# Two weight groups interleaved behind three norm boundaries, with early block loads and left sums, in a two-layer hybrid encoder

## The chip, the cores and the metric

The kernel runs on one core of a Trainium2 chip. The metric is the device time of one execution in microseconds; lower is better.

## What is computed

Two encoder layers on `x` of 256 tokens by 2048 features, all float32. Each layer adds a normed mixer output and a normed feed-forward output to the residual:

```python
for layer in range(DEPTH):                      # 2
    h = rms_norm(x, norm_mix_pre[layer])
    m = even_mixer(h, ...) if layer % 2 == 0 else diff_attention_mixer(h, ...)
    x = x + rms_norm(m, norm_mix_post[layer])
    h = rms_norm(x, norm_ffn_pre[layer])
    f = (silu(h @ w_gate) * (h @ w_up)) @ w_down
    x = x + rms_norm(f, norm_ffn_post[layer])
```

`even_mixer` is one input projection, a gated linear recurrence beside dilated attention, and an output projection. `diff_attention_mixer` projects to q, k and v, has two softmax maps per head, an RMSNorm per head, and an output projection. The feed-forward width is 5632, eleven groups of 512 columns.

## The kernel before, in words

**Units.** The work of TensorE (PE) is cut into units `u`: a weight block of 512 rows by 512 columns against the 256 tokens. A unit has two halves, `t` 0 and 1, of 128 tokens. To keep float32 precision a weight is split: ScalarE writes its high half (`hi`, L909, tile `w_hi`), VectorE the rest (`lo`, L1499, `w_lo`). A product is three passes of four matmuls: high by high, high operand by low weight, low operand by high weight (`product`, L1241). `w_hi` has four buffers, `w_lo` three, so `hi(u)` waits for unit `u - 4` and `lo(u)` for `u - 3`. Weights land in `raw0` to `raw2`; inside the feed-forward blocks `gx` and `queries` serve as `raw3` and `raw4`. SP issues every weight load, in one queue in program order, and each waits for the `lo` (or `form`) that frees its buffer.

**Order.** Each engine runs the same task list from `make_plan` and takes from it what is its own. Mixers are laid out by rules (`mixer_slots`, `run`). The four boundaries are different: the list is written out by hand in `boundary` (three of them) and `last_boundary`. A boundary is where the last output units of a sub-layer (`s0` to `s3`, one per 512 output columns `c`) meet the first units of the next. Per chunk `c` and half `t` it does: `add` (VectorE, L1579, bank to `yacc`), `y_square` (ScalarE), `y_gain` (GpSimd L1887 or VectorE L1571, times the norm's gain), `rms_y(t)` (VectorE statistic, then a pow on GpSimd, L1879), `update` (VectorE L1562, into the residual `xs`), `turn` (PE transposes `xs`, L1264; ScalarE writes `h_hi`, L955, VectorE `h_lo`, L1537), and `square` with `rms_x` for the next norm. That norm's scale is applied to the products' output, so products can start before it is known.

**Head and blocks.** The first feed-forward column group is the head: four `gate` units, then four `up` units. Then come ten blocks (`Body`). A block forms a product of 2 by 2 quarters with seven smaller multiplications, P1 to P7 (`single`, L1254), from sums of weight blocks (`form`, L1512 and on) and sums of operand quarters, the left sums S1 to S4. The left sums are computed once per layer by eight GpSimd instructions (`left_sums`, L1980 to L1996), then split like weights (ScalarE L1118, VectorE L1528). The first block goes P1, P5, the turn of the head's output (`gate_up`, VectorE L1773, writes `tok`; PE transposes it), P3, P6 and so on. P1 needs weight `g0`; P5 needs `u0 - g0` and S1; P3 needs `u1` and S4.

**Loads of the first block.** Before, SP issues `u1`, `u0`, `g0` after all head loads and behind the gains of the next norm.

## Time and profile before

| | |
|---|---|
| median of 3 runs | 2232.82 us (2232.05 to 2232.86) |
| profiled execution | 2234.35 us, span 2232.6 us |
| PE busy | 2202.4 us, 99% |
| VectorE (DVE) busy | 1688.6 us, 76% |
| ScalarE (ACT) busy | 1176.9 us, 53% |
| GpSimd (POOL) busy | 309.9 us, 14% |
| weight loads by SP | 414.29 MB, 53.0% of 16 DMA engines |

Busy time of PE says where it waits, not how well it is fed; an engine beside it can be full in one stretch and idle in the next, so shares are to be read by stretch.

### The profile page before, as it was taken

The numbers are of one execution on the slowest core, as the hardware profiler recorded it, in microseconds if no ns is written. First come the engines' busy times: TensorE is split into PE (matmuls) and PEld (weight loads), VectorE is DVE, ScalarE is ACT, GpSimd is POOL, SyncE is SP. The second block draws the span as 40 slices with busy tenths as digits, with TensorE's granted clock in tenths as the row PEclk, the third lists the DMA queues.
The fourth block names the chain that finished last, engine by engine and source line by source line (L and its number), as shares of the span: only waits on it lengthen the run. The fifth ranks groups of instructions, "written<-read, shape, count | busy, mean of one in ns | idle before, by whom it ended". The sixth has DMA issues, their size and how long they took to land.

```text
span 2232.6 us, 26301 instructions
## 1 busy us (share of the span) xinstructions
PE 2202.4 (99%) x10011; PEld 1812.0 (81%) x10011; DVE 1688.6 (76%) x1680; ACT 1176.9 (53%) x1330; POOL 309.9 (14%) x253
## 2 busy tenths in 40 slices
PE   8999999999999999999999999999999999999998
PEld 6888888788888888888787888787788888888886
DVE  5587467788888888888746555777888888888886
ACT  6677545545554444454655555546454444444543
POOL 0851001200000000000121001003000000000001
PEclk9999999999999999999999999999999999999999
DMA  8545444466564445664564545455565445565543
GB/s 306 184 162 172 167 132 151 170 226 226 189 225 174 172 171 205 222 226 152 177 214 137 170 151 169 170 169 191 196 219 186 173 171 204 208 226 204 211 170 113
DMA packets 213883, 416.52 MB, mean 187 GB/s; under 512 B 12328, under 2 KB 14976, under 8 KB 213248
## 3 DMA queue, kind: packets, MB, share of 16 engines
q1 hardware_dynamic: 213040, 414.29, 53.0%
q8 instruction: 81, 1.33, 0.2%
q10 hardware_dynamic: 720, 0.56, 0.1%
q14 instruction: 42, 0.34, 0.0%
HBM read 412.73 MB, written 2.10 MB: 186 GB/s over the span
## 4 chain that ended last, share of the span: by engine, by line
PE 92%; DVE 3%; DMA 2%; issue 1%; ACT 1%; SPq 1%; ACTq 0%; POOLq 0%; POOL 0%; DVEq 0%
PE acc L1241 69%; PE acc L1254 12%; PE tp L1264 2%; PE sc L1254 2%; PE pv L1254 2%; DMA raw<-in_ffn_w_gate 1%; PE sc L1344 1%; DVE w_lo L1499 1%; PE pv L1373 1%; PE sc L1340 1%; DMA raw<-in_ev_w_in 1%; PE pv L1368 1%; ACT w_hi L909 0%; DMA yacc<-in_x_T 0%; PE sc L1323 0%
## 5 line engine op out<-in xcount | busy, mean ns | idle before, releaser
L909 ACT ACTIVATE w_hi<-raw 128x2048 fp32r<-128x2048 f32 x321 | 612.9, 1915 | 454.8 <-DVE raw L1512 93.4
L1499 DVE TENSOR_TENSOR w_lo<-raw,w_hi 128x2048 fp32r<-128x2048 f32 x321 | 735.8, 2303 | 134.8 <-ACT w_hi L909 92.3
L1241 PE MATMUL acc<-w_hi,h_hi 128*128 128x512 f32 x1576 | 431.5, 396 | 4.4 <-ACT h_hi L955 2.7
L1241 PE MATMUL acc<-w_hi,h_lo 128*128 128x512 f32 x1576 | 423.3, 390 | 1.6 <-DVE h_lo L1537 1.4
L1241 PE MATMUL acc<-w_lo,h_hi 128*128 128x512 f32 x1576 | 422.6, 390 | 1.1 <-DVE w_lo L1499 1.1
L1241 PEld LDWEIGHTS acc<-w_hi,h_lo 128*128 128x128 f32 x1576 | 295.9, 188 | 64.9 <-DVE h_lo L1537 2.7
L1241 PEld LDWEIGHTS acc<-w_lo,h_hi 128*128 128x128 f32 x1576 | 296.0, 188 | 64.1 <-DVE w_lo L1499 1.6
L1241 PEld LDWEIGHTS acc<-w_hi,h_hi 128*128 128x128 f32 x1576 | 291.1, 188 | 64.6 <-issue 6.7
L1241 PE MATMUL acc<-w_hi,y_hi 128*128 128x512 f32 x832 | 224.5, 392 | 0.7 <-ACT y_hi L1113 0.7
L1241 PE MATMUL acc<-w_lo,y_hi 128*128 128x512 f32 x832 | 222.6, 389 | 0.0
L1241 PE MATMUL acc<-w_hi,y_lo 128*128 128x512 f32 x832 | 222.5, 389 | 0.0
L2002 POOL TENSOR_TENSOR probT<-probT,rgx 128x512 f32<-128x512 f32 x20 | 40.8, 2040 | 1143.0 <-ACT rgx L1148 1143.0
L1579 DVE TENSOR_TENSOR yacc<-acc,yacc 128x512 f32<-128x512 f32 x208 | 138.7, 686 | 76.0 <-PE acc L1241 76.0
L1241 PEld LDWEIGHTS acc<-w_lo,y_hi 128*128 128x128 f32 x832 | 156.2, 188 | 32.7
L1241 PEld LDWEIGHTS acc<-w_hi,y_lo 128*128 128x128 f32 x832 | 156.2, 188 | 32.5
L1241 PEld LDWEIGHTS acc<-w_hi,y_hi 128*128 128x128 f32 x832 | 155.1, 188 | 32.9 <-issue 1.6
L909 ACT ACTIVATE w_hi<-queries 128x2048 fp32r<-128x2048 f32 x60 | 115.0, 1916 | 122.3 <-DVE queries L1512 34.6
L909 ACT ACTIVATE w_hi<-gx 128x2048 fp32r<-128x2048 f32 x60 | 114.9, 1916 | 121.4 <-DVE gx L1512 34.7
L1499 DVE TENSOR_TENSOR w_lo<-gx,w_hi 128x2048 fp32r<-128x2048 f32 x60 | 137.2, 2286 | 17.1 <-ACT w_hi L909 17.1
L1499 DVE TENSOR_TENSOR w_lo<-queries,w_hi 128x2048 fp32r<-128x2048 f32 x60 | 137.2, 2286 | 16.1 <-ACT w_hi L909 16.1
L1254 PE MATMUL acc<-w_hi,lefts 128*128 128x512 f32 x320 | 88.6, 399 | 0.0
L1016 ACT ACTIVATE probT<-tp 128x256 f32<-128x256 f32 (+1 forms) x48 | 22.0, 457 | 114.6 <-PE pv L1373 65.0
(250 smaller groups left out, 2315.6 us busy)
## 6 DMA issues: line engine op xcount, KB each, us to landing
raw<-in_ffn_w_gate SPq DMA_DIRECT2D x56, 1024.0 KB, 5.3
raw<-in_ffn_w_up SPq DMA_DIRECT2D x56, 1024.0 KB, 6.7
raw<-in_ffn_w_down SPq DMA_DIRECT2D x56, 1024.0 KB, 10.3
raw<-in_od_w_in SPq DMA_DIRECT2D x48, 1024.0 KB, 5.1
raw<-in_ev_w_in SPq DMA_DIRECT2D x37, 1024.0 KB, 5.2
raw<-in_ev_w_out SPq DMA_DIRECT2D x16, 1024.0 KB, 5.1
gx<-in_ffn_w_up SPq DMA_DIRECT2D x16, 1024.0 KB, 7.0
queries<-in_ffn_w_up SPq DMA_DIRECT2D x16, 1024.0 KB, 7.2
```

What stands on the lines that cost most here:

```text
L909: act.activation(w_hi[u % HI][:, :, :], raw[place.buf][:, :, :], ACT.Copy).then_inc(hi_done, 1)
L1016: act.activation(flat_pt[:, 0:cols], flat_tp[:, 0:cols], ACT.Copy).then_inc(tp_free[task.e % 2], 1)
L1241: mm = pe.matmul(acc[n % 2][t][:, :], operand(lhs, a, k, t), w[:, k, :], start=first and k == 0 and j == 0, stop=last and k == KT - 1 and ...
L1254: mm = pe.matmul(bank, a[:, k, :], w[:, k, :], start=start and k == 0 and j == 0, stop=stop and k == KT - 1 and j == 2)
L1264: ins = pe.transpose(dst, src, ident[:, :])
L1340: mm = pe.matmul(sc[:, t, :], q[:, kt, t * P:(t + 1) * P], k[:, kt, task.i % 2, :], start=True, stop=True)
L1344: mm = pe.matmul(sc[:, :, :].rearrange("p m t -> p (m t)"), q[:, kt, t * P:(t + 1) * P], k[:, kt, :, :].rearrange("p m t -> p (m t)"), sta ...
L1368: mm = pe.matmul(pv[:, 0, t * HD:(t + 1) * HD], probT[:, j, t * P:(t + 1) * P], v[:, j, task.i * HD:(task.i + 1) * HD], start=j == 0, stop ...
L1373: mm = pe.matmul(pv[:, 0, 0:CV], flat_pt[:, j * P:(j + 1) * P], v[:, j, hd * CV:(hd + 1) * CV], start=j == 0, stop=j == 1)
L1499: dve.tensor_tensor(w_lo[u % LO][:, :, :], raw[plan.place[u].buf][:, :, :], w_hi[u % HI][:, :, :].bitcast(F32), ALU.subtract).then_inc(lo_ ...
L1579: dve.tensor_tensor(y, a, y, ALU.add).then_inc(acc_free[n % 2][t], 1)
L2002: pool.tensor_tensor(spare[1], spare[1], spare[3], ALU.add).then_inc(spread, 1)
```

## The change

1. The list of `boundary` is rewritten. Behind it six units follow instead of four, and they belong to two column groups that alternate by chunk: `gate` and `up` at the heads, q and v of group 0 in the odd mixer. The heads of attention group 0 start two slots later there.
2. P1 of a layer's first block runs ahead of the head's last `up` unit (`first_product`).
3. `left_sums` stands in the middle of the boundary, ahead of the pow of `rms_x`, not in the head's end. S1 and S3 are split one unit earlier, S2 and S4 ahead of `gate_up`.
4. `g0` and `u0` of the first block are loaded into `gx` and `queries` in the middle of the boundary (`early_load`).
5. A load takes the buffer that is released first, not the one longest in use.

```diff
-KEYS_SLOT = ((20, 31), (4,))
+KEYS_SLOT = ((20, 31), (6,))
+EARLY = ("g0", "u0")
...
+        if self.first:
+            self.u["P1"] = u - 1
...
+def loads_of(body):
+    return tuple(name for name in LOADS if not (body.first and name in EARLY))
...
-        order = [(w, g, 4 * i + g) for g in range(4) for i, w in enumerate("qkv")]
+        columns = {"q": 0, "k": 4, "v": 8}
+        order = [(w, g, columns[w] + g) for g in range(4) for w in ("qkv" if g else "qvk")]
...
+    if layer == 1:
+        starts[0] = evacs["k", 0].s + 3
...
     for i, s in enumerate(slots):
-        last = len(slots) - 1 - i
+        if i == len(slots) - 1:
+            tasks.append(Task("first_product", src=body))
         tasks += half(s, 0)
...
-        if last == 1:
-            tasks += [Task("form", src=body, what="P5"), hi(body.base + 1), lo(body.base + 1)]
-        if last == 0:
-            tasks += [left("S1"), left("S3")]
+        if i == len(slots) - 2:
+            tasks += [Task("form", src=body, what="P5"), left("S1"), left("S3"), hi(body.u["P5"])]
+        if i == len(slots) - 1:
+            tasks += [lo(body.u["P5"]), left("S2"), left("S4")]
         tasks += half(s, 1) + s.post
-    return tasks + [left("S2"), left("S4")]
+    return tasks
...
-    e, f, g, h = after
+    a0, a1, a2, a3, a4, a5 = after
...
+def with_left_sums(tasks, b, layer, body):
+    ready = max(i for i, task in enumerate(tasks)
+                if task.kind == "y_gain" and task.what == "pool" or task.kind == "T" and task.g == 1 and task.t == 1)
+    early = [Task("early_load", src=body, what=name) for name in EARLY]
+    return tasks[:ready + 1] + [Task("left_sums", b, layer)] + early + tasks[ready + 1:]
...
         head = [plan.slot(w, kg, n, kg == 0, kg == NC - 1, layer=layer)
-                for w, n in (("gate", n_gate), ("up", n_up)) for kg in range(NC)]
+                for kg in range(NC) for w, n in (("gate", n_gate), ("up", n_up))]
+        head[-1].u += 1
...
-        n_start = NC if before else 2 * NC
+        n_start = 2 * NC - 2 if before else 2 * NC
...
-        buf = min(buffers, key=lambda i: age[i])
+        buf = min(buffers, key=lambda i: max((when for _, _, when in free[i]), default=-1))
...
+                elif task.kind == "early_load":
+                    if task.what == EARLY[0]:
+                        sp.wait_ge(s_done, plan.heads_of[task.src.layer])
+                    block_load(task.src, task.what)
```

What it does to the engines' lists, first on PE at the end of the first head. Here `acc10` and `acc11` are the banks of the `up` group, `sc` is P1, `pv` is P5, and the transposes of `tok` are the turn. Before:

```order
L1241 MATMUL acc10<-w_hi3,h_lo 128x512 x4
L1241 MATMUL acc11<-w_hi3,h_hi 128x512 x4
L1241 MATMUL acc11<-w_lo0,h_hi 128x512 x4
L1241 MATMUL acc11<-w_hi3,h_lo 128x512 x4
L1254 MATMUL sc<-w_hi0,h_hi 128x512 x4
L1254 MATMUL sc<-w_lo1,h_hi 128x512 x4
L1254 MATMUL sc<-w_hi0,h_lo 128x512 x4
L1254 MATMUL pv<-w_hi1,y_hi 128x512 x4
L1254 MATMUL pv<-w_lo2,y_hi 128x512 x4
L1254 MATMUL pv<-w_hi1,y_lo 128x512 x4
L1264 MATMUL tp0<-ident,tok 128x128 x4
L1264 MATMUL tp1<-ident,tok 128x128 x4
```

And of the changed kernel:

```order
L1276 MATMUL sc<-w_hi3,h_hi 128x512 x4
L1276 MATMUL sc<-w_lo0,h_hi 128x512 x4
L1276 MATMUL sc<-w_hi3,h_lo 128x512 x4
L1263 MATMUL acc10<-w_hi0,h_hi 128x512 x4
L1263 MATMUL acc10<-w_lo1,h_hi 128x512 x4
L1263 MATMUL acc10<-w_hi0,h_lo 128x512 x4
L1263 MATMUL acc11<-w_hi0,h_hi 128x512 x4
L1263 MATMUL acc11<-w_lo1,h_hi 128x512 x4
L1263 MATMUL acc11<-w_hi0,h_lo 128x512 x4
L1276 MATMUL pv<-w_hi1,y_hi 128x512 x4
L1276 MATMUL pv<-w_lo2,y_hi 128x512 x4
L1276 MATMUL pv<-w_hi1,y_lo 128x512 x4
```

P1 (`sc`) has moved ahead of the last `up` unit; P5 follows that unit directly.

On VectorE at the same place, `raw1<-queries,raw1` is the form of P5, the `y_lo` and `lefts` rows are the low halves of the left sums, `tok` is `gate_up`, and the row behind it is the form of P6. Before:

```order
L1499 TENSOR_TENSOR w_lo1<-raw1,w_hi0 128x2048
L1512 TENSOR_TENSOR raw1<-queries,raw1 128x2048
L1499 TENSOR_TENSOR w_lo2<-raw1,w_hi1 128x2048
L1528 TENSOR_TENSOR y_lo<-prob,y_hi 128x4x128
L1528 TENSOR_TENSOR lefts<-rgx,lefts 128x512
L1773 SCALAR_TENSOR_TENSOR tok<-acc10,small,stage 128x512
L1773 SCALAR_TENSOR_TENSOR tok<-acc11,small,stage 128x512
L1528 TENSOR_TENSOR y_lo<-rgx,y_hi 128x4x128
L1528 TENSOR_TENSOR lefts<-probT,lefts 128x512
L1514 TENSOR_TENSOR raw1<-gx,raw1 128x2048
L1499 TENSOR_TENSOR w_lo0<-gx,w_hi2 128x2048
L1499 TENSOR_TENSOR w_lo1<-raw1,w_hi3 128x2048
```

And of the changed kernel, where the form of P5 is `gx<-queries,gx`:

```order
L1527 TENSOR_TENSOR w_lo1<-raw0,w_hi0 128x2048
L1540 TENSOR_TENSOR gx<-queries,gx 128x2048
L1556 TENSOR_TENSOR y_lo<-prob,y_hi 128x4x128
L1556 TENSOR_TENSOR lefts<-rgx,lefts 128x512
L1527 TENSOR_TENSOR w_lo2<-gx,w_hi1 128x2048
L1556 TENSOR_TENSOR y_lo<-rgx,y_hi 128x4x128
L1556 TENSOR_TENSOR lefts<-probT,lefts 128x512
L1801 SCALAR_TENSOR_TENSOR tok<-acc10,small,stage 128x512
L1801 SCALAR_TENSOR_TENSOR tok<-acc11,small,stage 128x512
L1542 TENSOR_TENSOR gx<-raw1,gx 128x2048
L1527 TENSOR_TENSOR w_lo0<-raw1,w_hi2 128x2048
L1527 TENSOR_TENSOR w_lo1<-gx,w_hi3 128x2048
```

All four left sums now stand ahead of `gate_up`; the form of P6 and the low halves of P3 and P6 stand behind it as before.

On PE in the first boundary, around the first transpose of `xs`. Before:

```order
L1241 MATMUL acc11<-w_hi3,h_hi 128x512 x4
L1241 MATMUL acc11<-w_lo1,h_hi 128x512 x4
L1241 MATMUL acc11<-w_hi3,h_lo 128x512 x4
L1264 MATMUL tp0<-ident,xs 128x128 x2
L1264 MATMUL sc<-ident,xs 128x128 x2
L1264 MATMUL tp1<-ident,xs 128x128 x2
L1264 MATMUL pv<-ident,xs 128x128 x2
L1241 MATMUL acc00<-w_hi0,h_hi 128x512 x4
L1241 MATMUL acc00<-w_lo2,h_hi 128x512 x4
```

And of the changed kernel:

```order
L1263 MATMUL acc11<-w_hi3,h_hi 128x512 x4
L1292 MATMUL tp0<-ident,xs 128x128 x2
L1292 MATMUL sc<-ident,xs 128x128 x2
L1263 MATMUL acc11<-w_lo1,h_hi 128x512 x4
L1263 MATMUL acc11<-w_hi3,h_lo 128x512 x4
L1263 MATMUL acc00<-w_hi0,h_hi 128x512 x4
L1263 MATMUL acc00<-w_lo2,h_hi 128x512 x4
L1263 MATMUL acc00<-w_hi0,h_lo 128x512 x4
L1292 MATMUL tp1<-ident,xs 128x128 x2
L1292 MATMUL pv<-ident,xs 128x128 x2
L1263 MATMUL acc10<-w_hi1,h_hi 128x512 x4
L1263 MATMUL acc10<-w_lo0,h_hi 128x512 x4
```

The transpose of chunk 0 stands behind the first pass of the last output unit's half instead of behind all of it, that of chunk 1 behind the first `gate` half, and an `up` half (`acc10`) follows before chunk 1 is used.

## Rows read from the trace of the kernel before

**Rows 1.** The page's first part: busy time, share of the span and instructions.

```profile
PE 2202.4 (99%) x10011; PEld 1812.0 (81%) x10011; DVE 1688.6 (76%) x1680; ACT 1176.9 (53%) x1330; POOL 309.9 (14%) x253
```

**Rows 2.** Waits of PE, its two largest: us in total, times, longest us.

```profile
engine line waited for: us in total, times, longest us
PE acc L1254 <- DVE w_lo L1499: 5.4, 2, 2.7
PE pv L1254 <- DVE y_lo L1528: 3.7, 2, 2.6
```

**Rows 3.** Windows: length, busy us (and instructions) of each engine, PEclk, DMA share, GB/s.

```profile
360.00:380.00 20.00, 19.11 (x89) 15.77 (x88) 14.41 (x16) 9.83 (x20) 6.18 (x5) 1.00 0.48 158
380.00:400.00 20.00, 19.51 (x97) 15.73 (x96) 18.60 (x42) 16.34 (x41) 2.38 (x2) 1.00 0.35 110
420.00:440.00 20.00, 14.94 (x69) 11.81 (x67) 14.76 (x11) 9.73 (x9) 1.40 (x2) 1.00 0.24 88
500.00:520.00 20.00, 20.00 (x89) 16.43 (x88) 19.83 (x10) 12.57 (x9) 0.00 (x0) 1.00 0.29 93
1080.00:1100.00 20.00, 18.65 (x85) 15.01 (x84) 17.57 (x27) 13.01 (x27) 8.54 (x6) 1.00 0.49 156
...
1560.00:1580.00 20.00, 16.13 (x69) 12.82 (x68) 20.00 (x15) 11.21 (x9) 0.00 (x0) 0.91 0.16 52
```

**Rows 4.** Timeline of PE, first head to first block: start, us, instruction [idle before].

```profile
427.24 1.07 PE L1254 MATMUL sc<-w_hi,h_hi 128*128 128x512 f32 x4
...
432.68 1.19 PE L1254 MATMUL pv<-w_hi,y_hi 128*128 128x512 f32 x4 [2.56 <-DVE y_lo L1528]
...
436.33 1.18 PE L1254 MATMUL acc<-w_hi,lefts 128*128 128x512 f32 x4
440.21 1.20 PE L1254 MATMUL acc<-w_lo,lefts 128*128 128x512 f32 x4 [2.70 <-DVE w_lo L1499]
...
442.19 1.08 PE L1254 MATMUL acc<-w_hi,y_hi 128*128 128x512 f32 x4
```

**Rows 5.** The same at the second head, and a window with its granted clock.

```profile
1561.41 1.20 PE L1254 MATMUL pv<-w_hi,y_hi 128*128 128x512 f32 x4 [1.16 <-DVE y_lo L1528]
...
1568.94 2.08 PE L1254 MATMUL acc<-w_lo,lefts 128*128 128x512 f32 x4 [2.71 <-DVE w_lo L1499]
...
1572.23 1.09 PE L1254 MATMUL acc<-w_hi,y_hi 128*128 128x512 f32 x4
...
1570.00:1575.00 5.00, 5.00 (x20) 4.05 (x19) 5.00 (x3) 3.69 (x5) 0.00 (x0) 0.81 0.00 0
```

**Rows 6.** The chain's transfer, then ScalarE and VectorE, at the first head's end.

```profile
407.00 14.28 DMA raw<-in_ffn_w_gate
...
421.31 1.92 ACT L909 ACTIVATE w_hi<-raw 128x2048 fp32r<-128x2048 f32 x1 [10.00 <-DMA raw<-in_ffn_w_gate]
...
437.87 2.28 DVE L1499 TENSOR_TENSOR w_lo<-gx,w_hi 128x2048 fp32r<-128x2048 f32 x1
```

**Rows 7.** Timeline of VectorE, first boundary.

```profile
370.54 2.29 DVE L1499 TENSOR_TENSOR w_lo<-raw,w_hi 128x2048 fp32r<-128x2048 f32 x1
...
375.98 1.41 DVE L1562 SCALAR_TENSOR_TENSOR xs<-yacc,small,xs 128x512 f32<-128x512 f32 x2
377.31 3.38 DVE L1499 TENSOR_TENSOR w_lo<-raw,w_hi 128x2048 fp32r<-128x2048 f32 x1
...
381.20 0.59 DVE L1537 SCALAR_TENSOR_TENSOR h_lo<-tp,pre,h_hi 128x128 fp32r<-128x128 f32 x2
...
385.01 0.69 DVE L1571 TENSOR_TENSOR yacc<-yacc,gq 128x512 f32<-128x512 f32 x1
```

**Rows 8.** Timeline of GpSimd, first boundary and left sums.

```profile
376.96 4.87 POOL L1887 TENSOR_TENSOR yacc<-yacc,gq 128x512 f32<-128x512 f32 x2 [1.43 <-ACT junk L925]
...
410.29 1.29 POOL L1980 TENSOR_TENSOR prob<-h_hi,h_lo 128x512 f32<-128x512 f32 x1
411.66 3.22 POOL L1987 TENSOR_TENSOR prob<-prob,probT 128x512 f32<-128x512 f32 x1
```

More of the change, by code:

```diff
@@ L176, in put @@
         return task
-    if layer == 0:
-        for kg in range(NC):
-            for _, g, cb in order[:2]:
-                slots.append(plan.slot(w_in, kg, plan.n + g, kg == 0, kg == NC - 1, cb=cb, region="h", layer=layer))
-        plan.n += 2
+    for kg in range(NC):
+        for i, (_, _, cb) in enumerate(order[:2]):
+            slots.append(plan.slot(w_in, kg, plan.n + i, kg == 0, kg == NC - 1, cb=cb, region="h", layer=layer))
+    plan.n += 2
     for i, (what, g, cb) in enumerate(order):
-        if layer == 0 and i < 2:
+        if i < 2:
             s = len(slots) - 2 + i
@@ new lines, in boundary @@
+    tasks += [y_gain(1, 0, "dve"), lo(u + 4), add(s2, 0)] + half(s3, 0, [y_square(s0, 0)], [y_gain(0, 0, "dve")])
+    tasks += [y_square(s2, 0), add(s3, 0), y_square(s3, 0), y_gain(2, 0), rms_y(0)] + half(s2, 1, [], [add(s1, 1)])
+    tasks += [y_square(s0, 1), update(0, 0), add(s2, 1), hi(u + 6), lo(u + 5)]
+    tasks += half(s3, 1, [turn(0, 0), y_square(s1, 1)])
+    tasks += [add(s3, 1), update(1, 0), y_gain(0, 1, "dve"), y_gain(1, 1), y_square(s2, 1), y_square(s3, 1), rms_y(1), update(0, 1)]
@@ L471, in make_plan @@
         plan.n += 6 * NF
-        n_start = NC if before else 2 * NC
-        start = boundary(2 * layer, before, slots[:NC]) if before else first_boundary(slots[:n_start])
-        tasks = (start + run(slots[n_start:-NC]) + boundary(2 * layer + 1, slots[-NC:], head[:NC]) + head_end(head[NC:], bodies[0]))
+        n_start = 2 * NC - 2 if before else 2 * NC
+        start = boundary(2 * layer, before, slots[:n_start]) if before else first_boundary(slots[:n_start])
+        tasks = (start + run(slots[n_start:-NC]) + with_left_sums(boundary(2 * layer + 1, slots[-NC:], head[:-2]), 2 * layer + 1, layer, bodies[0]) + head_end(head[-2:], bodies[0]))
         number(plan, tasks)
@@ L1257, in single, with rows, first_product @@
                 mm.then_inc(unit_done, 1)
+            def rows(kg, t):
+                return [b[:, kg * KT:(kg + 1) * KT, t * P:(t + 1) * P] for b in (h_hi, h_lo)]
+            def first_product(body):
+                single(body.u["P1"], product1, *rows(0, 0), True, True)
             def transposes(e, pieces):
@@ L1387, in down_operand @@
                     transposes(e + t, quarter(e + t, tok, t))
-                def rows(kg, t):
-                    return [b[:, kg * KT:(kg + 1) * KT, t * P:(t + 1) * P] for b in (h_hi, h_lo)]
                 def open_bank(body, name, column, t):
@@ L1960, in task_of @@
                     zero_keys(task)
-                elif task.kind == "sums" and task.what == LEFT[0]:
+                elif task.kind == "left_sums":
                     left_sums(task.b, task.layer)
```

86 lines of the change are left out of this document (40 added, 46 removed).

## The prediction

> **What bounds the kernel now.** I read the page first: PE is busy 99% of the span, VectorE 76% [rows 1]. So only time in which PE waits, or runs at the lower clock, can be had, and the question is where it lies. The waits of PE name its releasers; the two largest are the low half of a weight (`w_lo`, L1499) and the low half of a left sum (`y_lo`, L1528) [rows 2]. The windows then place them. A stretch inside the blocks has PE at 20.00 of 20 us [rows 3], though VectorE is at 19.83 there: blocks can give nothing. PE falls short by 0.89 + 0.49 = 1.38 us at the first boundary that the change rewrites, 1.35 at the second (the third repeats it, 1.34), by 5.06 us in 420:440, and by 3.87 us in 1560:1580 [rows 3].
>
> The order in time shows what the large ones are. At the first head's end PE waits 2.56 us ahead of P5 and 2.70 us in the middle of P3 [rows 4], 5.26 together (0.20 lies past 440). At the second it waits 1.16 and 2.71, and then the granted clock is 0.81 in 1570:1575 [rows 5], a mean between its levels of 1.2 and 2.4 GHz, after 3.87 us of waits. From 1568.94 to the next product's start at 1572.23 are 3.29 us, against 1.98 at full clock (440.21 to 442.19) [rows 4, 5]: 1.3 us lost. All that the change can reach is thus 1.38 + 1.35 + 1.34 + 5.26 + 3.87 + 1.3 = 14.5 us.
>
> Why P5 waits: ScalarE was idle 10.00 us for `g0`, P1's weight, and behind it a low half, a form, a low half and the left sums follow one another [rows 6]. That load was issued last of a burst that could start only behind the head's last weights.
>
> **The change part by part.** PE, VectorE and ScalarE do the same products, transposes, halves and updates. On VectorE only the gains go from 4 to 6 per boundary (2 x 0.69 us, 385.01 in [rows 7]); GpSimd has 2 fewer.
>
> *Early loads, buffers.* `g0` and `u0` go to `gx` and `queries`, which nothing holds. SP is past the load of unit 59 once unit 56's low half is done, which was at 372.83 before (370.54 + 2.29) [rows 7] and comes no later now, and then issues them: some 30 us before P1's high half. The 14.28 us wait for the transfer [rows 6] goes. In the blocks every buffer is freed no later than before, and PE does not wait there: 0.
>
> *P1 ahead of the last head unit, sums earlier.* P1 (3 passes of 0.91 us, 427.24 and on [rows 4]) only trades places with work of the same length, but `form P5`, its high and low half and S1 now have the last up unit (5.45 us) as cover. P5's wait (2.56, 1.16) goes to 0. Behind it a chain is left. VectorE does the last `gate_up`, then forms P6, then lowers P3, in this order; the last head product gates the first. From that product's end E, `gate_up` takes 0.1 + 0.7 (as long as a gain of its size), the low half 2.28 (to 440.15, where P3 went on) [rows 6] and the form, of the same size, 2.2: E + 5.3. PE has P5, the turn and P3's first pass in between, 432.68 to about 437.24, or 4.56 us [rows 4]. So 0.75 us of P3's 2.70 remain, twice 0.75 = 1.5.
>
> *Boundaries.* The first transpose needs `update(0,0)`. It stood behind the last `t` 1 product's end; now it stands behind the first third of it, and `update(0,0)` is ready by about 375.8 (375.98 began it before [rows 7]) for 376.0. I carried VectorE's list forward by the durations of [rows 7] (update 0.70, gain 0.69, four operand lows 1.1, weight low 2.28, add 0.69), starting at 355.9 for unit 52. PE comes to seven points with a margin under 0.4 us, and I get these waits: 0.1 for unit 55's bank, 0.3 for `update(1,0)`, 0.1 for `update(0,1)`, 0.3 for the low half of chunk 1, and 0.5 for chunk 2 and for unit 60's low half together. That is 1.3 us at a head boundary. The second boundary has no left sums, and I take 0.6. A margin missed by 0.1 us costs 0.1, so the bounds are 0 (all met) and, above, the rival of the sums.
>
> *The sums on GpSimd.* This is the unknown. Before they ran at 407 to 421, where VectorE did little. Now eight instructions run among VectorE's densest work, six of them as early as chunk 1's second half allows. A gain on GpSimd issued at 376.96 took 4.87 us for two where one alone takes 1.28, and the `w_lo` beside it 3.38 instead of 2.28: one stood while the other ran [rows 7, 8]. The sum beside a `w_lo` took 3.22 instead of 1.29 [rows 8]. So an instruction of GpSimd costs VectorE between 0 (it fell in a gap) and 1.28 us. I take two of the five that lie ahead of unit 60's low half as blocking, in part, since VectorE has 2 us free at 397, and they are in the 1.3 above. Later ones don't matter: PE asks for unit 63's low half at 421, and VectorE has it by about 416.5. The Trainium skill (SBUF — State Buffer, Who interferes with whom) says that a VectorE instruction with two SBUF inputs and a GpSimd one that reads SBUF exclude each other, and the second blocks fully. The rows agree; by that rule alone, with none in a gap, the sum would be that of the third case below.
>
> *Odd mixer.* q and v of group 0 interleave, and its heads start two slots later; their transposes still come a slot before the next group's values. Neither of the waits in [rows 2] lies there. I take 0, and 1 us as the bound.
>
> *Clock.* With 0.75 us of wait in place of 3.87 the fall goes, since the 1.4 us waits of the boundaries had none (1.00 in [rows 3]). The Trainium skill (TensorE: Matmul & The Clock Gate, What's actually happening) has the throttle follow recent business, and the fall in [rows 5] is of that kind; but the first head, with 5.26 us, had none.
>
> **Sum.** 14.5 less what remains, 1.3 + 1.3 + 0.6 + 1.5 = 4.7: a gain of 9.8 us. The profiled execution took 2234.35 us (span 2232.6, 1.75 outside it), 1.5 above the median of the runs. 2234.35 - 9.8 = 2224.6; against the median 2232.82 it is **2223.0**.
>
> **Rivals.** (1) *All margins are met*: 3.2 us more, 2219.8. For it: the boundaries of before show waits of 0.9 and 0.5 only, with VectorE 93% busy. Against: six margins in a row. (2) *The sums block VectorE each time*: three more of the five at 1.28 less 1.2 of slack is 2.6 a head, 5.2 in all: 2228.2. For it [rows 8], against it the gap at 397. (3) *The wait only moves*: the high half of S3, `silu` or the last sums come late on ScalarE or GpSimd (pow of the statistic stands behind the sums now), so `gate_up`, form P6 and P3 follow. Each us past E is a us of PE, and at 3.9 a head the change is worth nothing: 2231. For it: before, P5's lateness came by just this sort of queue. Against: the sums have over 10 us of room. (4) *Slower*: the gain on GpSimd and the five sums, six instructions, all delay work that PE is about to ask for, 6 x 1.28 = 7.7, with the boundary's own 0.8, P3's 0.75 and a fall of the clock of 1.3: 10.5 us a head where before lost 6.6. Twice 3.9, less 0.75 at the second boundary, is +7.1: 2239.9. It decides from the point at which four of six reach PE in full. Against it: PE is ahead of no low half by less than 0.3 us at more than a few places, and GpSimd waits too. That the change doesn't do what it says would need SP to hold the early loads back, but it stands behind a wait that is over by 369.
>
> **Chances.** My forecast (2220.5 to 2226) 0.55; (1) 0.12; (2), to 2231, 0.20; (3) 0.05; (4) 0.08. 0.2% is 4.5 us, about what a measurement of this kernel can tell from no change, so the line is at 2228.4. Half of (2) lies beyond it. Faster 0.55 + 0.12 + 0.10 = 0.77, same 0.10 + 0.05 = 0.15, slower 0.08. The range takes (1) and three quarters of (2): 2219 to 2229.5; the forecast's own is 2220.5 to 2226.
>
> **What would show it.** In the profile after: no wait ahead of P5, ScalarE without the 10 us for `in_ffn_w_gate`, one wait of about 0.75 us on `w_lo` in P3 at each head; waits on `h_lo`, `xs` and `w_lo` of 1 to 1.5 us in a head boundary, and about half at the second; granted clock 1.00 behind both heads; blocks with PE at 20.00 as before. Wrong it would be by a `w_lo` in the boundary over 3 us long beside a sum, with PE waiting for it, by a P3 wait over 2 us, or by new waits of PE in group 0 of the odd mixer.

## The result and the profile after

The changed kernel takes 2218.41 us (median of 4 runs, 2217.9 to 2219.6) against 2232.84 for the kernel before beside it: ratio 0.9936, 95% interval 0.9924 to 0.9948. It is faster by 14.4 us. The forecast was 2223.0 in a range from 2219.0, so the gain is 4.6 us larger than forecast and the time lies 0.6 us under the range. Repeated unchanged, the kernel gave 2219.56 and 2217.90.

First the page's busy times of after, to be held against [rows 1]:

```profile
PE 2199.2 (99%) x10011; PEld 1810.1 (82%) x10011; DVE 1692.9 (76%) x1686; ACT 1173.1 (53%) x1330; POOL 304.2 (14%) x247
```

They say little, since work was only moved. PE's waits (total, times, longest) say more; the two groups of [rows 2] have gone down to one:

```profile
PE acc L1263 <- ACT h_hi L903: 3.8, 1, 3.8
PE acc L1225 <- POOL gq L1996: 1.5, 1, 1.5
PE acc L1276 <- DVE w_lo L1527: 1.4, 2, 0.7
```

The first two lie in the start-up (at 32.10 and 1.47 us). The third is P3's low half, twice 0.71 us, where 2.70 and 2.71 stood in [rows 4, 5]. The windows of PE alone (length, busy and instructions, granted clock, DMA share, GB/s) show the places of [rows 3]: no wait at 360 to 400, where 0.89 and 0.49 stood, none at the second boundary, none at the third (20.00 in 1480:1500 and in 1500:1520, not printed), and the 0.71 alone at the heads (the second head now lies in 1540:1560):

```profile
360.00:380.00 20.00, 20.00 (x93) 1.00 0.79 272
380.00:400.00 20.00, 20.00 (x97) 1.00 0.39 131
400.00:420.00 20.00, 20.00 (x94) 1.00 0.72 258
420.00:440.00 20.00, 19.29 (x90) 1.00 0.13 42
...
1080.00:1100.00 20.00, 20.00 (x96) 1.00 0.36 122
...
1540.00:1560.00 20.00, 19.29 (x89) 1.00 0.15 52
```

**A clock that leaves the start-up out.** PE transposes `stage` in fixed places of the program, and nothing ahead of the first two of them is changed. I take the second as a landmark (some expectations below call it the first; another stands 9.05 us ahead of it). In before and in after it begins at:

```profile
64.03 1.03 PE L1264 MATMUL tp<-ident,stage 128*128 128x128 f32 x8
```
```profile
61.92 1.03 PE L1292 MATMUL tp<-ident,stage 128*128 128x128 f32 x8
```

In after's second and third profile it begins at 62.20 and 60.77. The second alone would not have ruled out that the change shortens the start (my rival was 61.9 within 0.3); the third does. The three profiles of after have spans of 2217.0, 2217.3 and 2216.0 us. Less these starts that is 2155.08, 2155.10 and 2155.23: from there to the end this kernel repeats within 0.15 us, and what varies is the start, by 1.4 us here and from 60.4 to 64.3 us over all profiles. Before has 2232.6 - 64.03 = 2168.57. I use this remainder below as **R**. It resolves 0.5 us where the granted clock stays at 1.00 but for the last 20 us, as in after. Where it falls behind a wait, as in before, b1, a1, a2, a4, b2, c3 and f1, a fall costs 1.2 to 1.7 us and need not come in each execution, and each of these kernels has one profile only. Its three parts, cut at the first transposes of `tok` at each head:

| kernel | R | to the first head | to the second | to the end |
|---|---|---|---|---|
| before | 2168.57 | 371.51 | 1128.73 | 668.33 |
| after | 2155.08 | 367.20 | 1122.79 | 665.09 |

The change is worth 13.49 us of R: 4.31, 5.94 and 3.24. The listed waits that went are 1.38 + 2.56 = 3.94 in the first part, 1.35 + 1.34 + 1.16 + (2.70 - 0.71) = 5.84 in the second, and 2.71 - 0.71 = 2.00 in the third. That leaves 0.37, 0.10, and 1.24, which by difference is the lower clock of [rows 5], put at 1.3. The other 0.9 of the medians' 14.4 is not in R. The start-up varies by more than that, so it is the likely place, but executions without a profile don't show it.

### The profile page after: what moved, and what is told of

The parts are those of the page before. It is cut to its first block, busy times and chain, and to the rows that moved or that the text cites. A ratio compares the mean times of both kernels' runs of the same rounds, so it can differ in the third digit from the quotient of the medians.

```text
span 2217.0 us, 26301 instructions
## 1 busy us (share of the span) xinstructions
PE 2199.2 (99%) x10011; PEld 1810.1 (82%) x10011; DVE 1692.9 (76%) x1686; ACT 1173.1 (53%) x1330; POOL 304.2 (14%) x247
## 4 chain that ended last, share of the span: by engine, by line
PE 97%; DVE 1%; DMA 1%; issue 0%; ACT 0%; SPq 0%; POOLq 0%; POOL 0%; DVEq 0%; ACTq 0%
PE acc L1263 73%; PE acc L1276 12%; PE tp L1292 2%; PE sc L1276 2%; PE pv L1276 2%; PE sc L1374 1%; DMA raw<-in_ev_w_in 1%; PE pv L1403 1%; PE sc L1370 1%; PE pv L1398 1%; PE sc L1353 0%; PE pv L1353 0%; DVE w_lo L1527 0%; SPq L789 0%; PE pv L1292 0%
## 5 line engine op out<-in xcount | busy, mean ns | idle before, releaser
L1527 DVE TENSOR_TENSOR w_lo<-raw,w_hi 128x2048 fp32r<-128x2048 f32 x301 | 689.5, 2304 | 57.7 <-PE acc L1263 40.8
L931 ACT ACTIVATE w_hi<-raw 128x2048 fp32r<-128x2048 f32 x301 | 572.9, 1911 | 152.4 <-PE acc L1263 105.9
L1263 PEld LDWEIGHTS acc<-w_hi,h_lo 128*128 128x128 f32 x1576 | 295.6, 188 | 61.9
L931 ACT ACTIVATE w_hi<-gx 128x2048 fp32r<-128x2048 f32 x70 | 134.4, 1920 | 221.0 <-DVE gx L1540 83.8
L931 ACT ACTIVATE w_hi<-queries 128x2048 fp32r<-128x2048 f32 x70 | 134.4, 1920 | 220.4 <-DVE queries L1540 83.9
L1527 DVE TENSOR_TENSOR w_lo<-gx,w_hi 128x2048 fp32r<-128x2048 f32 x70 | 160.0, 2286 | 7.9 <-ACT w_hi L931 7.9
L1527 DVE TENSOR_TENSOR w_lo<-queries,w_hi 128x2048 fp32r<-128x2048 f32 x70 | 160.0, 2286 | 7.9 <-ACT w_hi L931 7.9
L1840 DVE TENSOR_TENSOR prob<-acc,prob 128x512 f32<-128x512 f32 x20 | 13.8, 692 | 100.3 <-PE acc L1263 100.3
```

Of the source, the lines that this page charges most:

```text
L931: act.activation(w_hi[u % HI][:, :, :], raw[place.buf][:, :, :], ACT.Copy).then_inc(hi_done, 1)
L1263: mm = pe.matmul(acc[n % 2][t][:, :], operand(lhs, a, k, t), w[:, k, :], start=first and k == 0 and j == 0, stop=last and k == KT - 1 and ...
L1527: dve.tensor_tensor(w_lo[u % LO][:, :, :], raw[plan.place[u].buf][:, :, :], w_hi[u % HI][:, :, :].bitcast(F32), ALU.subtract).then_inc(lo_ ...
L1840: dve.tensor_tensor(out, acc[n % 2][t][:, :], other, ALU.add).then_inc(acc_free[n % 2][t], 1)
```

## The experiments

**The parts one at a time.** The table names four edits: the boundaries, the place where GpSimd forms the left sums, the place of P1, and the loads of `g0` and `u0`. These loads have three states. "Old" is that of before: behind the gains of the next norm, `g0` last. "Early" is that of the changed kernel, in the middle of the boundary. "Late" is a third one: behind the load of the last head unit, but with `g0` first, ahead of the gains, into its own buffer `gx`.

| run | boundaries | sums | P1 | its loads | median us | R less R of before |
|---|---|---|---|---|---|---|
| before | old | late | late | old | 2232.8 | 0 |
| b1 | new | late | late | old | 2250.2 | +16.4 |
| e2 | old | late | early | early | 2222.9 | -9.0 |
| f1 | old | early | late | late | 2226.4 | -5.2 |
| b2 | old | early | early | early | 2228.9 | -3.0 |
| a2 | new | late | early | early | 2230.5 | -0.2 |
| e1 | new | early | late | late | 2218.3 | -13.0 |
| a1 | new | early | early | late | 2227.3 | -5.6 |
| a3 | new | early | late | early | 2218.2 | -13.7 |
| after | new | early | early | early | 2218.4 | -13.5 |

Intervals of the ratio to before: b1 1.0062 to 1.0092, e2 0.9942 to 0.9971, f1 0.9964 to 0.9983, b2 0.9975 to 0.9994, a2 0.998 to 1.0, a1 0.997 to 0.999, e1 0.9923 to 0.9952, a3 0.9921 to 0.9951. The effects do not add up. The cleanest reading is from the four rows with P1 and its loads early. With late sums the new boundaries cost 8.8 us (e2, a2); with early sums they bring 10.5 (b2, after). Early sums cost 6.0 us in the old boundaries (e2, b2) and bring 13.3 in the new ones (a2, after). The medians say the same (7.6, 10.5, 6.0 and 12.1), though a2 and b2 each hold a fall of the clock.

**Boundaries alone** (b1): the changed kernel with every other edit undone, the loads too.

```diff
-        if i == len(slots) - 1:
-            tasks.append(Task("first_product", src=body))
...
-    return tasks[:ready + 1] + [Task("left_sums", b, layer)] + early + tasks[ready + 1:]
+    return tasks
```

> The kernel before with the new order of the three boundaries alone (chunks interleaved); P1, loads, sums and the choice of buffers as before. My theory: the waits of the boundaries (1.38, 1.35 and 1.34 us) go to 0 as in the changed kernel, those at the two heads (5.26 and 3.87, and 1.3 of lower clock) stay: 2232.8 less 4.1 is 2228.7, range 2227.5 to 2230. Rival, that the boundary's time is only moved to the head, because the load of P1's weight and the sums come no earlier while PE does: 2232.8, with PE's wait ahead of P5 longer by 1.4 at the first head.

Measured: 2250.2, slower than before by 17.4. Neither theory had that. The boundaries' waits did go (20.00 in 360:400), and this came up at the head. On PE (start, duration, instruction, idle before):

```profile
436.31 2.07 PE L1274 MATMUL pv<-w_hi,y_hi 128*128 128x512 f32 x4 [7.50 <-DVE y_lo L1554]
...
444.95 1.80 PE L1274 MATMUL acc<-w_hi,lefts 128*128 128x512 f32 x4 [2.21 <-ACT w_hi L929]
448.19 2.07 PE L1274 MATMUL acc<-w_lo,lefts 128*128 128x512 f32 x4 [1.44 <-DVE w_lo L1525]
```

On ScalarE and GpSimd one sees why:

```profile
420.02 1.92 ACT L929 ACTIVATE w_hi<-raw 128x2048 fp32r<-128x2048 f32 x1 [8.39 <-DMA raw<-in_ffn_w_gate]
421.84 0.61 ACT L945 ACTIVATE junk<-xs 128x512 bf16<-128x512 f32 x1
...
423.33 0.63 ACT L945 ACTIVATE junk<-xs 128x512 bf16<-128x512 f32 x1
...
424.53 2.69 POOL L1905 TENSOR_TENSOR small<-small 128x2 f32<-128x2 f32 x1 [41.70 <-DVE small L1578]
...
431.29 3.19 POOL L2013 TENSOR_TENSOR prob<-prob,probT 128x512 f32<-128x512 f32 x1
```

The interleaved list puts the last squares of the row norm (`junk`) behind the high half of P1's weight. In before they ended at 404.37, ahead of it. Here ScalarE stood 8.39 us for that weight's transfer with three squares behind it; the pow began at 424.53 in place of 404.85, and the left sums, behind the pow, ended 20 us later. P5 waited for them. The granted clock then fell to 0.79 in 420:440 and 0.78 in 440:460, which is part of the loss. In a2 below, with late sums too but `g0` loaded early, the sums end at 430.3 and not at 442.3, so the old load is part of the cause.

**Sums late** (a2).

```diff
-    return tasks[:ready + 1] + [Task("left_sums", b, layer)] + early + tasks[ready + 1:]
+    return tasks[:ready + 1] + early + tasks[ready + 1:] + [Task("left_sums", b, layer)]
```

> The changed kernel, but GpSimd forms the left sums behind the pow of rms_x, as before the change. If the early sums are a part of the gain, they now start at about 412 to 414, VectorE and ScalarE lower S3 some 6 us later, silu and gate_up follow, and PE waits ahead of P3 or in it for 2 to 4 us per head: 2222 to 2226. Rival, that the early sums only cost (GpSimd beside VectorE's weight halves, 3.38 and 3.31 us instead of 2.28 in the changed kernel): PE's two waits of 0.71 us stay as they are or go, 2217 to 2218.4.

Measured: 2230.5, 12 us slower than after; R + 13.3 (below, "R +" and "R -" are against after). With P1's weight there in time the pow still came at 412.44 and the sums ended at 430.3. PE waited 1.41, 1.09 and 2.81 us at the first head and as much at the second, with a granted clock of 0.95 (440:460) and 0.91 (1560:1580) behind them. That early sums belong to the new boundaries is shown; I had the sign, and 3.6 to 7.6 of the 12 us.

**Loads late** (a1), and **both late** (e1: a1 and a3 together).

```diff
+        if i == len(slots) - 1:
+            tasks += [Task("early_load", src=body, what=name) for name in EARLY]
...
-    early = [Task("early_load", src=body, what=name) for name in EARLY]
-    return tasks[:ready + 1] + [Task("left_sums", b, layer)] + early + tasks[ready + 1:]
+    return tasks[:ready + 1] + [Task("left_sums", b, layer)] + tasks[ready + 1:]
```

> The changed kernel, but the loads of g0 and u0 stand on SP's queue behind the load of the last head unit and no longer in the middle of the boundary. If the 14.28 us wait of before for g0 was removed by the early issue, SP can issue them only at about 405.6 (where the changed kernel issues its next load), in a burst; at the 7.6 to 12.8 us that such loads took the weight lands at 413 to 418, and ScalarE wants it at 417.7: P1's first product comes 0 to 1.5 us late per head, 2218.4 to 2221.4. Rival, that gx and queries as buffers (nothing holds them) are what matters and not the place of the issue: 2218.4, no wait in PE's list. Rival, that the early issue is the heart of the change: PE waits 2.5 us or more at both heads, 2223.5 or more.

> The changed kernel with the early loads behind the last head unit's load and P1 behind the last head unit's products: both edits undone that cost +8.9 us and -0.2 us one at a time. If ScalarE's and VectorE's queues are what was held in the first of them (the high half of P1's weight, 8.39 us late, stood ahead of everything up to the sums' halves and the form P5), P1 behind the last head unit lets that high half stand later in the queue but it waits for the same transfer: 2225 to 2229, as with the loads alone. Rival, that P1's early place is what makes the late load dear: 2220 to 2222, PE's waits under 2 us per head. Rival, that P1's place gives the loads less cover: 2231 or more.

Measured: 2227.3 and 2218.3. For a1 the third case's time came (2223.5 or more), with waits of 0.24, 0.62 and 2.82 us at the first head, 0.30 and 2.81 at the second, and a clock of 0.91 in 420:440. All three cases for e1 missed. In a1 my margin of 0 to 1.5 us was for P1 alone; what counted was the queue behind it. ScalarE in a1, then in e1:

```profile
410.72 1.92 ACT L932 ACTIVATE w_hi<-gx 128x2048 fp32r<-128x2048 f32 x1 [8.39 <-DMA gx<-in_ffn_w_gate]
```
```profile
406.56 1.92 ACT L927 ACTIVATE w_hi<-raw 128x2048 fp32r<-128x2048 f32 x1 [4.86 <-DMA raw<-in_ffn_w_up]
...
409.99 1.94 ACT L927 ACTIVATE w_hi<-gx 128x2048 fp32r<-128x2048 f32 x1
```

In a1 P1 stands ahead of the last unit but its load behind that unit's: ScalarE waits for the second transfer of the burst while the first lies there, and everything behind is some 4 us later. In e1 use and issue have one order, and at 409.99 the weight needs no wait. So the early loads are what P1's early place needs; with P1 late they bring 0.7 us of R over the late ones (a3 against e1). Neither run has the old loads: here SP issues `g0` at 402.13 and 401.50, ahead of the gains and of `u1`, and in before last, from 407.00 on. What that alone brings in the new boundaries, no run tests.

**P1 late** (a3).

```diff
-        if self.first:
-            self.u["P1"] = u - 1
```

> The changed kernel, but P1 stands behind the last head unit's products again, as before the change. My theory: form P5, its two halves and S1 lose their cover of one up unit (5.45 us). P1's end to P5's high half is form 2.2 plus high half 1.9 plus what is in the way, against P1's three passes only, so PE waits 1.5 to 3 us ahead of P5 at both heads and the 0.71 us in P3 may go: 2220 to 2223. Rival, that the early loads alone took the wait away: 2218.4 within 1 us.

Measured: 2218.2, R - 0.2. The rival holds: P5's wait did not return. ScalarE takes `g0` at 411.93 without a wait, and P5's halves need no cover. That the early sums are needed for this is not tested.

**Buffers alone** (a4).

> The kernel before with one edit: a load takes the buffer that is released earliest instead of the one next by age. My theory: PE waits for no transfer in the blocks and P1's load still stands last in its burst: 2232.8 within 1.5 us. Rival, that the burst ahead of P1's weight starts earlier by this alone (ScalarE's 10.00 us of idle shrink): 2230 or less.

Measured: 2232.1, ratio 0.9989 to 1.0007, 0.45 us of R more than before. No change, as forecast, and ScalarE's 10.00 us of idle time stay. But the profile isn't that of before: behind a wait of 2.62 us ahead of P5 at the first head (before: 2.56) the clock fell to 0.91 in 420:440, where before has 1.00 [rows 3], and P3 waited 1.09 in place of 2.70. The three parts differ by +1.65, -1.39 and +0.19. One profile of a kernel whose clock can fall is good to 1.5 us in a part.

**The old boundaries with the rest** (b2), **its sums late** (e2), **early sums with P1 and its loads late** (f1).

> The complement of the boundaries alone: boundaries, unit order and odd mixer of before, with P1 early, early loads, early sums and buffers by earliest release. My theory: waits of the boundaries stay at 1.38, 1.35 and 1.34 us, those at the heads go to 0.71 each and the lower clock goes: 5.26 + 3.87 + 1.3 - 1.42 = 9.0 less than 2232.8, 2223.8, range 2222.5 to 2225.5; with the boundaries alone the two gains add up to the whole. Rival, that the two parts overlap (each takes the same wait away): the sum of both gains is over 15 us; or that each needs the other: under 12.

> The kernel with the old boundaries and all the rest of the change (2228.9 us), but with the left sums behind the pow of rms_x. If GpSimd's sums are what makes VectorE late in the old order (a wait of 2.15 us for a chunk's low half at 394.81, and low halves of a weight of 3.38 us beside them), that wait goes back to the 0.5 us of before at both heads, 3.3 us in all, and the heads' end gets worse if the sums come too late there. In the old order rms_x stands ahead of the last head unit's work, so I expect the heads to wait 1 to 3 us each: 2227 to 2232. Rival, that the 2.15 us come from the new place of P1's and the loads' tasks in the list and not from the sums: the wait stays at 2.15.

> The last corner: boundaries of before and early sums, with P1 and its loads late. Without the early sums this corner is the kernel before (2232.4), with P1 and the loads early it was 2228.9. If the waits of before at the heads came from the sums standing behind what ScalarE held up for P1's weight (my theory by now), the early sums take them away as the early loads do: no wait ahead of P5, under 1 us in P3, and the 2.15 us at 394.8 for a chunk's low half come in: 2228.9 within 1.5. Rival, that ScalarE's 10.00 us behind the burst hold form P5 and its halves anyway: PE still waits 2.56 and 2.70 us and the boundary's 2.15 come on top: 2235 or more.

Measured: 2228.9, 2222.9 and 2226.4. b2 missed its range by 3.4 us, and its last rival came: together the gains of b1 and b2 are under 12. In e2 P1 and its loads alone take R down by 9.04 us; I had 9.0 from the rows (5.26 + 3.87 + 1.3 - 1.42), and there that sum holds. For e2 itself I had expected waits of 1 to 3 us a head and 2227 or more; PE waits 0.89 in P3 at each head and not at all ahead of P5.

f1 came out 1.0 us under its range: the 2.15 us wait is there, and PE waits for nothing at either head (20.00 in 420:440 and in 1560:1580). It would be wrong to credit the early sums with that. f1 also has `g0` first of its burst and splits S1 and S3 ahead of P5's halves. SP issues `g0` at 404.88, and ScalarE waits 2.18 us for it:

```profile
413.83 1.92 ACT L926 ACTIVATE w_hi<-gx 128x2048 fp32r<-128x2048 f32 x1 [2.18 <-DMA gx<-in_ffn_w_gate]
```

By the landmark that is 416.67 on the clock of before, where it was 421.31 with 10.00 us of waiting [rows 6]. And in before the sums were not what P5 lacked. GpSimd had S1 (`prob`) ready at 411.66 + 3.22 = 414.88 [rows 8], and ScalarE split it only at 429.61, behind P5's high half, which waited for the form and so for `g0`:

```profile
427.79 1.92 ACT L909 ACTIVATE w_hi<-raw 128x2048 fp32r<-128x2048 f32 x1 [4.56 <-DVE raw L1512]
429.61 0.61 ACT L1118 ACTIVATE y_hi<-prob 128x512 fp32r<-128x512 f32 x1
```

In every run that loads `g0` first, PE doesn't wait ahead of P5's first pass; in before, b1 and a4, which load it last, it does. No run has early sums with the old loads, so their share isn't measured; the rows speak for the load. Against f1, b2 has P1 and its loads early and is 2.1 us of R slower: 1.5 of it in the first part, where its clock fell to 0.91, and 0.71 us of waiting in P3 at each head. VectorE and GpSimd of b2:

```profile
386.95 3.38 DVE L1526 TENSOR_TENSOR w_lo<-raw,w_hi 128x2048 fp32r<-128x2048 f32 x1
390.25 1.77 DVE L1589 SCALAR_TENSOR_TENSOR xs<-yacc,small,xs 128x512 f32<-128x512 f32 x1
391.95 1.77 DVE L1598 TENSOR_TENSOR yacc<-yacc,gq 128x512 f32<-128x512 f32 x1
...
386.51 1.66 POOL L2007 TENSOR_TENSOR prob<-h_hi,h_lo 128x512 f32<-128x512 f32 x1 [0.33 <-DVE h_lo L1564]
388.25 3.22 POOL L2014 TENSOR_TENSOR prob<-prob,probT 128x512 f32<-128x512 f32 x1
```

and what PE then does:

```profile
394.81 1.22 PE L1262 MATMUL acc<-w_hi,h_lo 128*128 128x512 f32 x4 [2.15 <-DVE h_lo L1564]
```

A low half of 3.38 us for 2.28, an update of 1.77 for 0.75 and a gain of 1.77 for 0.69: three instructions in a row, each 1.0 to 1.1 longer beside a sum. With the sums late (e2) the wait is gone (19.99 in 380:400, against 17.85). This is rival (2) of the prediction, and it is real in the old order.

**More sums** (c3): each sum of two halves three times.

```diff
-                    pool.tensor_tensor(dst.rearrange("p (k c) -> p k c", k=KT), hi_ap.bitcast(F32), lo_ap.bitcast(F32),
+                    for again in range(3):
...
+                        pool.tensor_tensor(dst.rearrange("p (k c) -> p k c", k=KT), hi_ap.bitcast(F32), lo_ap.bitcast(F32),
```

> The changed kernel with each sum of two halves on GpSimd formed three times: 8 more GpSimd additions of 128x512 per head, all without use. In the old order of the boundary with early sums PE waited 2.15 us for a chunk's low half behind them, in the changed one not at all. If GpSimd's instructions cost VectorE up to 1.1 us each (a low half of a weight of 3.38 in place of 2.28), eight more take at least 5 us out of VectorE's 2 to 4 us of slack, and PE waits 1 to 4 us per head: 2220.5 to 2226. Rival, that VectorE has enough slack and the sums only end about 15 us later, on GpSimd, so that S1 to S4 are late for P5 and P3: the waits lie ahead of P5 and in P3 and VectorE's halves are not longer: 2222 or more. If neither, 2218.4.

Measured: 2236.6, R + 17.8. Both of my cases came, and the size is far beyond the first (2220.5 to 2226). In the boundary VectorE's two updates at 386.96 took 3.46 us (in after, beside one sum, 2.44), and PE waited 1.01 and 0.45; and the sums ended at 431, so that `gate_up`, behind the left sums on VectorE, was 3.87 us late:

```profile
390.48 0.44 PE L1292 MATMUL tp<-ident,xs 128*128 128x128 f32 x2 [1.01 <-DVE xs L1590]
...
397.55 0.41 PE L1292 MATMUL tp<-ident,xs 128*128 128x128 f32 x2 [0.45 <-DVE h_lo L1565]
...
435.67 1.97 PE L1292 MATMUL tp<-ident,tok 128*128 128x128 f32 x8 [3.87 <-DVE tok L1801]
```

**The margins of the boundary** (c1, c2): VectorE gets useless additions ahead of `update(0,0)` in all three boundaries.

```diff
-    tasks += [y_square(s0, 1), update(0, 0), add(s2, 1), hi(u + 6), lo(u + 5)]
+    tasks += [y_square(s0, 1)] + [Task("pad")] * 1 + [update(0, 0), add(s2, 1), hi(u + 6), lo(u + 5)]
```

> The changed kernel with one more addition of 128x512 on VectorE (0.6 to 0.7 us) ahead of update(0,0) at each of the three boundaries. By the margins as I replayed them (0.3 to 0.5 us missed in the list already) every added us reaches PE: three times 0.65 or more, 2220.4 or above. By the reading that the trace after gives (no wait at all in the boundaries, so all seven margins are met by something): each boundary hides its slack, and PE waits 0.2 to 0.5 us in each: 2219 to 2220. Rival, that the boundaries have over 0.65 us of slack: 2218.4.

> The changed kernel with additions of 128x1024 and 128x512 on VectorE (1.7 to 1.9 us together) ahead of update(0,0) at each of the three boundaries. No slack: 3 x 1.8 = 5.4 us, 2223.8. A slack of 0.3 per boundary: 4.5 us, 2222.9. A slack of 0.65: 3.4 us, 2221.8. The difference to the smaller addition gives the slope; it is 1.15 us per boundary, 3.4 us in all, if both lie beyond the slack, and less if VectorE's later gaps take it up at some points.

Measured: 2219.4 and 2222.3; R + 1.20 and + 4.63. The additions put `update(0,0)` back by 0.60 (372.14 to 372.74 in c1) and by 1.73 (371.82 to 373.55 in c2). The first part of R, with one boundary in it, grew by 0.38 and 1.53, the second part, with two, by 0.83 and 3.05. So a boundary hides 0.2 us (0.60 - 0.40, 1.73 - 1.53), and beyond it every us is one of PE. The tightest point has a margin of 0.2 us, and it is met. The list of waits of c2 names the point, the first transpose of `xs`, three times 1.2 us:

```profile
PE tp L1292 <- DVE xs L1590: 3.6, 3, 1.2
```

**The form between** (d1, repeated as d1_again), and the same **with P1 late** (d2): form P6 moves between the two instructions of `gate_up`.

```diff
                 for t in range(NT):
+                    if t:
+                        between()
...
-                form(body, "P6")
+                if not body.first:
+                    form(body, "P6")
```

> The changed kernel unedited, once more. Its profile gives the spread of what lies ahead of the first head unit's work: PE's first transposes of stage began at 64.03 us in the profile of before and at 61.92 in that of after, though nothing ahead of them was changed, and between 60.38 and 64.30 in the eight experiments so far. If that part varies from execution to execution, the time from there to the end is 2155.1 again within 0.3 us, with waits of 0.71 twice in P3, and the median is 2218.4 within 1 us. Rival, that the change itself shortens the start: the transposes begin at 61.9 again within 0.3.

> The changed kernel with form P6 between the two gate_up instructions of VectorE, where it is idle 1.83 us, in place of behind both. If P3's 0.71 us are gate_up, form, low half in this order, the low half of P3 now starts right behind the second gate_up or the form, at about E + 1.1 instead of E + 3, PE's wait in P3 is 0 at both heads and the time is 1.4 less: 2217.0, within 0.3. Rival, that the form (2.28 us in a gap of 1.83) pushes the second gate_up back by 0.45 and PE waits ahead of the transposes of tok instead: 2218 to 2218.8.

> The changed kernel with form P6 between the two gate_up instructions and P1 behind the last head unit's products. P1's place changed nothing (2218.2), with waits of 0.54 us in P3 at each head; with the form out of that chain they go: 2217.0 within 0.5. Rival, that the order gate_up, form, gate_up makes the second one late because PE has no P1 ahead of it as cover now: 2218 to 2219.5.

> The changed kernel unedited, as the measure for the next run in the same call: 2218.4 to 2219.6, PE's transposes of stage anywhere between 60.4 and 64.3 us.

> Form P6 between the two gate_up instructions, a second time. In its profile the time from PE's transposes of tok at the first head to the end was 1785.8 us against 1787.9 in the changed kernel, 2.1 us less for two listed waits of 0.71. If that is its whole worth, the medians of this call differ by 2.1, within 0.7. Rival, that the 2.8 us of the last call are real: something ahead of the first head is faster too.

Measured: d1 2216.7 beside after's 2219.6, and 2216.5 beside 2217.9 (ratios to before 0.9929 and 0.9932, after 0.9944 and 0.9938); d2 2219.6 (0.9925 to 0.9958). After's own repeats lie 0.2 us above and 0.5 below what I had expected of them. By medians the difference of d1 to after is 2.8 and 1.4, and the intervals overlap; by R it is 2155.10 and 2155.23 against 2152.93 and 2153.04, 2.2 both times. VectorE and PE in after, then in d1:

```profile
426.59 0.75 DVE L1801 SCALAR_TENSOR_TENSOR tok<-acc,small,stage 128x512 f32<-128x512 f32 x1 [1.83 <-PE acc L1263]
427.26 2.28 DVE L1542 TENSOR_TENSOR gx<-raw,gx 128x2048 f32<-128x2048 f32 x1
429.45 2.29 DVE L1527 TENSOR_TENSOR w_lo<-raw,w_hi 128x2048 fp32r<-128x2048 f32 x1
...
429.91 1.18 PE L1276 MATMUL acc<-w_hi,lefts 128*128 128x512 f32 x4
431.80 1.20 PE L1276 MATMUL acc<-w_lo,lefts 128*128 128x512 f32 x4 [0.71 <-DVE w_lo L1527]
```
```profile
425.89 2.28 DVE L1542 TENSOR_TENSOR gx<-raw,gx 128x2048 f32<-128x2048 f32 x1
428.09 0.74 DVE L1804 SCALAR_TENSOR_TENSOR tok<-acc,small,stage 128x512 f32<-128x512 f32 x1
428.75 2.28 DVE L1527 TENSOR_TENSOR w_lo<-raw,w_hi 128x2048 fp32r<-128x2048 f32 x1
...
431.09 1.18 PE L1276 MATMUL acc<-w_hi,lefts 128*128 128x512 f32 x4
432.11 1.10 PE L1276 MATMUL acc<-w_lo,lefts 128*128 128x512 f32 x4
```

The chain that I had named for P3 is cut and the wait is 0. In d2 nothing is won over a3 (R 2154.88 and 2154.87), against my 2217.0: with P1 late VectorE comes to `gate_up` when both halves are ready (427.08, two in a row, in a3), so there is no gap for the form. In the new boundaries this gap is all that P1's early place brings, and only d1 uses it.

The traces also tell two causes of a wait in P3 apart. With P1 early VectorE stands for the last head product ahead of the second `gate_up`, 1.83 us in after and 1.97 in b2, and both wait 0.71 in P3, whatever the boundaries: the chain starts at that product. With P1 late its three passes lie behind that product as cover. In f1 the wait is then 0. In a3 it is still 0.54, because there VectorE itself is late: `silu` stands behind P5's high half on ScalarE (424.05; in f1 at 408.59, as the old order has all `gate` units first), and VectorE waits 0.80 us for the `y_hi` behind it.

## Why the prediction was right or wrong

*P5's wait to 0*, *P3 at 0.75*, *the clock*, *the blocks at 0*, *the odd mixer at 0*: each stands in the profile after as put down. P3's wait is 0.71 at both heads, and d1 shows it to be the chain from the last product over `gate_up` and the form. *The removable 14.5 us* were somewhat low: d1 has none of these waits left and is 15.6 us of R under before.

*The boundaries: this step failed.* The 1.3 + 1.3 + 0.6 = 3.2 us of remaining waits measured 0, so rival (1), at 0.12, is what came. For these waits I had laid VectorE's instructions end to end by their durations. The rows of after:

```profile
374.39 2.28 DVE L1527 TENSOR_TENSOR w_lo<-raw,w_hi 128x2048 fp32r<-128x2048 f32 x1
376.58 0.60 DVE L1565 SCALAR_TENSOR_TENSOR h_lo<-tp,pre,h_hi 128x128 fp32r<-128x128 f32 x2
377.11 0.60 DVE L1565 SCALAR_TENSOR_TENSOR h_lo<-sc,pre,h_hi 128x128 fp32r<-128x128 f32 x2
377.62 0.68 DVE L1607 TENSOR_TENSOR yacc<-acc,yacc 128x512 f32<-128x512 f32 x1
378.22 0.74 DVE L1590 SCALAR_TENSOR_TENSOR xs<-yacc,small,xs 128x512 f32<-128x512 f32 x1
378.88 0.69 DVE L1599 TENSOR_TENSOR yacc<-yacc,gq 128x512 f32<-128x512 f32 x1
379.48 0.15 DVE L1578 TENSOR_REDUCE small<-small 128x1 f32<-128x4 f32 x1
```

The first six rows last 2.28 + 0.60 + 0.60 + 0.68 + 0.74 + 0.69 = 5.59 us, but the seventh starts 5.09 us after the first: each starts some 0.08 us ahead of the modelled end of the one before. By my prices the stretch was 2.28 + 1.1 + 0.69 + 0.70 + 0.69 = 5.46. An error of 0.4 us in eight instructions is more than the points' margins of 0.1 to 0.3, and it adds up along the list. One of the points can be followed: I had `update(1,0)` 0.3 us late. In the rows it ends at 378.22 + 0.74 = 378.96, and PE's transpose of that chunk begins at 379.25, without a wait. The 5.46 in place of 5.09 accounts for this point; for the others it is argued, since the whole list isn't on record. The one margin that I gave by a row of before (0.2 us for the first transpose, 375.8 against 376.0) is the one that the additions of c1 and c2 measured: 0.2. The bound of 0 (all met) was in the working, and the range from 2219 took it in; what it left out is the spread of the start-up.

*The sums: the cost was right, the step around them was not.* I weighed them as a risk of 0 to 1.28 us each and never priced what they bring. In the new order they meet VectorE too (a pair of updates at 386.03 took 2.44 in place of 1.40, the low half at 398.68 took 3.38), but mostly from 398 on, where VectorE has a lead to spend; in the old order they cost the 2.15 us of b2. And without them in front the new boundaries lose, 8.8 us with early loads (a2 against e2) and 16.4 with the old ones (b1), in place of the 4.1 that I had as their most. My sum has no such term. Had only part of the change been asked, my sum, which adds terms, would have been off by 20 us in b1.

For the case in which no sum falls in a gap the prediction points at "the third case below". That is a slip: the case in which every sum delays VectorE is rival (4), 2239.9. The runs lie far from it, since most sums meet VectorE where it has a lead. Rival (3) is loose as well: at 3.9 us a head the change would still be worth 2 us.

*P1 ahead of the last head unit.* I gave this step, with the loads, the whole 2.56 + 1.16 of P5. The loads earn it: with P1 late and `g0` loaded first P5 doesn't wait either (a3, e1, f1). So the cause that I named, `g0` last of its burst, stands, and the cover of one `up` unit is not needed. The total came near because the rows showed what there was to get, whichever edit gets it.

*The last 0.9 us* of the medians are outside R, most likely start-up, which I had taken as fixed. By R the time would be 2232.8 - 13.5 = 2219.3; it is this share that put 2218.4 under the range, and a second median of 2219.56 lies inside it. That the range was missed by so little, or at all, is chance; that the boundaries wait for nothing is not.

## What to carry to other kernels

Ask of each late operation what it stands behind on its queue, and of each reordering what it puts behind a wait that was harmless so far: here three squares behind one transfer turned a gain of 4 us into a loss of 16. Terms of a sum add only where each edit works without the others: the new boundaries bring 10.5 us with early sums and cost 8.8 without. When an experiment undoes an edit, check that it brings back the old state and not a third one, as "late" loads did here. The profile of before bounds the total but can't share it out, and a list replayed for margins under 0.5 us has to go by starts, not by durations. Where the start-up varies, time the rest from a landmark in the trace.
